# Local attention of one decoder layer handled by pairs of head groups: scores on halves of the array's rows, outputs on halves of its columns

## The chip, the core and the metric

The kernel runs on one core of a Trainium2 chip. A core has TensorE (PE, matmuls and transposes into PSUM), VectorE (DVE), ScalarE (ACT), GpSimd (POOL) and SyncE (SP, which issues DMAs). Each engine takes its instructions in the order in which they are written, and they meet through semaphores. The metric is the device time of one execution in microseconds; less is better.

## What is computed

One step of a two-layer hybrid decoder over a prompt of 1024 tokens and eight samples of 8 tokens. The part that changes is the sliding-window attention of the second layer: 8 query heads of 64 in two groups of 4, one key and value head of 64 for each group, a learned sink for each head, blocks of 128 prompt tokens that see themselves and the block before.

```python
WINDOW = 128   # HQ_D = 8 query heads, HKV_D = 2 key heads, HD_D = 64

def _sink_probs(s, mask, sink):
    s = jnp.where(mask, s, -jnp.inf)
    m = jnp.maximum(jnp.max(s, axis=-1, keepdims=True), sink)
    p = jnp.exp(s - m)
    return p / (jnp.sum(p, axis=-1, keepdims=True) + jnp.exp(sink - m))

def _swa_prompt(q, k, v, sinks):
    ...
    kk = jnp.concatenate([jnp.concatenate([pad, kb[:, :-1]], axis=1), kb], axis=2)
    vv = jnp.concatenate([jnp.concatenate([pad, vb[:, :-1]], axis=1), vb], axis=2)
    s = jnp.einsum('bnqgrd,bnkgd->bngrqk', qb, kk) * (HD_D ** -0.5)
    ...
    p = _sink_probs(s, mask[None, :, None, None], ...)
    o = jnp.einsum('bngrqk,bnkgd->bnqgrd', p, vv)
```

The samples do the same over a cached window of 128 keys and their own 8 tokens. Everything is float32.

## The kernel before

The kernel is a row of stages, one after the other, each a block with a program for every engine and a barrier behind it. Most of its time goes to projections (`pass_of`, lines 327 to 329). The stage in question is one call of `_attend` (line 1431), at line 2821, and stands between `prepare_attention` and the output projection of the mixer.

Its work is cut into 20 **units**. The 16 prompt units are block j = 0 to 7 by head group s = 0 or 1, in the order (0,0), (0,1), (1,0) and so on; the 4 sample units are two sets of four samples by group. A unit is four heads of 128 query rows against W keys (W is 256, and 128 for the first two units; a sample unit is one 128 by 192 tile). It passes through these steps:

- `scores(u)` on PE: four matmuls of a 64-row contraction (line 2778; group 0 lies in partitions 0 to 63 of the operands, group 1 in 64 to 127), into one of two score buffers, each two PSUM banks.
- `peak(u)` on DVE: the mask is added while the scores are copied to SBUF (line 1506), the row maximum is taken (1510), and three small operations make the bias of the exponential (1513 to 1517).
- exponentials on ACT (1574, four with row sums, and 1578 for the sink).
- `norm(u)` on DVE: sum and reciprocal (1534, 1537); with `shared=True` POOL does the multiplication by the reciprocal (1557).
- `turn(u)` on PE: transposes of the probabilities (1472) into banks 4 and 5; ACT copies them to SBUF (1588).
- `outputs(u)` on PE (line 2784): the values of a group are a 128 by 128 tile in which the other group's 64 columns are zero, so both units of a block add into one PSUM bank, 6 or 7 in turn.
- `place(u)` on ACT, after the second unit of a block: the bank is copied to its place (2789, 2810).

What sets the order is written out by hand. PE runs `scores(0)`, `scores(1)` and then for each u `scores(u+2)`, `outputs(u-1)`, `turn(u)`. DVE runs `peak(0)` and then `peak(u+1)`, `norm(u)`. ACT runs exponentials(u), copies(u-1), place(u-2). `scores(u+2)` waits for the exponentials of u (`att_exped`), `turn(u)` for POOL's `att_normed`, `outputs` for ACT's `att_pt_ready`. Probabilities have three buffers (`depth=3`), turned probabilities two. SP's program stores the window's keys and values at the start of the block.

## Time and profile before

| | |
|---|---|
| median of 3 runs | 3163.52 us (3162.08 to 3167.64) |
| the profiled execution | 3164.11 us, its span 3162.3 us |
| PE busy over the span | 3001.6 us (95%) |
| DVE, ACT, POOL busy | 1555.0, 539.7, 1049.9 us |
| the stage of local attention | from 1959.8 to 2057.1 us of the span |
| TensorE's mean granted clock over the span | 0.972 of full speed |

The busy shares are averages over stages that have different limits. A float32 matmul appears as two records in the trace (the transposes as one), so the four score matmuls of a unit are `x8`. Ends of matmul records are modelled; the distance from one group's start to the next group's start is what the group took.

### The profile page before, as it was taken

The page shows a single profiled execution, that of the slowest core. Times are in us where ns is not written, and L with a number is a line of the kernel's source. Part 1 is how long each engine was busy: PE and PEld are TensorE (multiplying, and loading weights), DVE is VectorE, ACT ScalarE, POOL GpSimd, SP SyncE. Part 2 cuts the span into 40 slices and gives each one's busy share as a digit, 9 for nine tenths or more (in the row PEclk, how much of TensorE's full clock was granted, in tenths as well). Part 3 has the DMA queues.
Part 4 walks back from the last instruction along what each step waited for, and adds up shares of the span by engine and source line. Part 5 has one row for each costly group of instructions (what it writes and reads, how often), then busy time and mean ns, then how long its engine had stood idle before and what let it go on. Part 6 is the DMA issues. An engine that isn't in the chain of part 4 may idle for free. (4 is left out here: it accounts for less than half of the span.)

```text
span 3162.3 us, 43894 instructions
## 1 busy us (share of the span) xinstructions
PE 3001.6 (95%) x18191; PEld 2873.6 (91%) x18191; DVE 1555.0 (49%) x1895; ACT 539.7 (17%) x864; POOL 1049.9 (33%) x525
## 2 busy tenths in 40 slices
PE   7989998899999999999999996998989999999999
PEld 6979898789999999998998984698879999999999
DVE  4155734466436346166254446545447526436253
ACT  3101302530000000002111032612431000000000
POOL 3312432034344343343322121333033334334343
PEclk9989999999999999999998997999999999999999
DMA  3111222311111111113101120031411111111112
GB/s 124 47 35 50 75 64 60 134 51 46 42 45 45 42 47 41 52 37 105 49 27 35 35 81 15 1 117 55 145 43 42 42 50 40 41 52 39 48 43 82
DMA packets 274643, 175.95 MB, mean 56 GB/s; under 512 B 15390, under 2 KB 261534, under 8 KB 274526
## 3 DMA queue, kind: packets, MB, share of 16 engines
q1 hardware_dynamic: 265502, 169.83, 17.7%
q10 hardware_dynamic: 9024, 4.46, 0.5%
q8 instruction: 86, 1.41, 0.2%
q14 instruction: 31, 0.25, 0.0%
HBM read 158.00 MB, written 16.27 MB: 55 GB/s over the span
## 5 line engine op out<-in xcount | busy, mean ns | idle before, releaser
L327 PE MATMUL psum<-moving_hi,w_hi 128*128 128x384 f32 (+1 forms) x3888 | 1291.7, 332 | 51.1 <-DVE moving_lo L384 17.8
L328 PE MATMUL psum<-moving_lo,w_hi 128*128 128x384 f32 (+1 forms) x3888 | 1278.1, 329 | 0.0
L329 PE MATMUL psum<-moving_hi,w_lo 128*128 128x384 f32 (+1 forms) x3888 | 1277.9, 329 | 0.0
L289 POOL TENSOR_TENSOR w_hi<-w_raw,one 128x1024 fp32r<-128x1024 f32 (+2 forms) x236 | 404.7, 1715 | 1910.0 <-PE psum L329 1617.8
L327 PEld LDWEIGHTS psum<-moving_hi,w_hi 128*128 128x128 f32 x3888 | 738.9, 190 | 63.5 <-issue 49.3
L328 PEld LDWEIGHTS psum<-moving_lo,w_hi 128*128 128x128 f32 x3888 | 739.1, 190 | 2.0 <-issue 2.0
L329 PEld LDWEIGHTS psum<-moving_hi,w_lo 128*128 128x128 f32 x3888 | 738.1, 190 | 0.0
L294 POOL TENSOR_TENSOR w_lo<-w_raw,w_hi 128x1024 fp32r<-128x1024 f32 (+2 forms) x236 | 573.3, 2429 | 18.5
L368 DVE TENSOR_TENSOR residual<-psum,residual 128x768 f32 x192 | 130.1, 719 | 487.9 <-PE psum L329 487.0
L327 PE MATMUL psum<-hidden_hi,w_hi 128*128 128x384 f32 (+1 forms) x1056 | 344.6, 326 | 3.1 <-DVE hidden_lo L2104 3.1
L329 PE MATMUL psum<-hidden_hi,w_lo 128*128 128x384 f32 (+1 forms) x1056 | 345.1, 327 | 0.0
L328 PE MATMUL psum<-hidden_lo,w_hi 128*128 128x384 f32 (+1 forms) x1056 | 344.6, 326 | 0.0
L2058 ACT ACTIVATE constants<-constants 128x1088 f32<-128x1088 f32 x44 | 49.0, 1113 | 1373.9 <-DVE constants L2091 1373.9
L327 PEld LDWEIGHTS psum<-hidden_hi,w_hi 128*128 128x128 f32 x1056 | 198.2, 188 | 3.6 <-DVE hidden_lo L2104 3.6
L329 PEld LDWEIGHTS psum<-hidden_hi,w_lo 128*128 128x128 f32 x1056 | 198.2, 188 | 0.0
L328 PEld LDWEIGHTS psum<-hidden_lo,w_hi 128*128 128x128 f32 x1056 | 198.2, 188 | 0.0
L2074 DVE TENSOR_TENSOR constants<-psum,work_r 128x768 f32<-128x768 f32 x44 | 42.1, 958 | 218.1 <-PE psum L329 218.1
L2096 DVE TENSOR_TENSOR constants<-psum,constants 128x768 f32<-128x768 f32 x88 | 59.6, 719 | 156.8 <-PE psum L329 156.8
L2102 DVE CAST hidden_hi<-constants 128x1088 f32 x44 | 111.5, 2534 | 6.6 <-DVE constants L2099 2.6
L372 DVE TENSOR_TENSOR work_r<-work_r 128x1088 f32<-128x1088 f32 x40 | 74.6, 1866 | 51.2 <-ACT work_r L377 51.2
L377 ACT ACTIVATE work_r<-residual 128x1088 f32 x40 | 44.6, 1115 | 298.9 <-DVE residual L368 298.9
L2082 DVE TENSOR_SCALAR constants<-constants 128x64 f32<-128x64 f32 x44 | 82.3, 1871 | 0.0
(342 smaller groups left out, 2727.0 us busy)
## 6 DMA issues: line engine op xcount, KB each, us to landing
w_raw<-in_ffn_w_gate SPq DMA_DIRECT2D x44, 512.0 KB, 3.8
w_raw<-in_ffn_w_up SPq DMA_DIRECT2D x44, 512.0 KB, 3.8
w_raw<-in_ffn_w_down SPq DMA_DIRECT2D x48, 384.0 KB, 3.4
w_raw<-in_od_w_in SPq DMA_DIRECT2D x22, 512.0 KB, 3.8
w_raw<-in_ev_w_in SPq DMA_DIRECT2D x20, 512.0 KB, 3.9
w_raw<-in_mem_w_kv SPq DMA_DIRECT2D x16, 512.0 KB, 4.0
work_h<-in_cache_mem_kT SPq DMA_DIRECT2D x4, 2048.0 KB, 8.3
work_h<-in_cache_mem_v SPq DMA_DIRECT2D x4, 2048.0 KB, 13.1
```

The costliest lines, as they stand in the source:

```text
L289: nc.gpsimd.tensor_tensor(hi, raw, ONE.to_broadcast([P, kt * P]), ALU.mult).then_inc(own.sem, 1)
L294: eng.tensor_tensor(lo, raw, hi.bitcast(F32), ALU.subtract).then_inc(w_split.sem, 1)
L327: pe.matmul(out, sh, mh, start=(k == 0), stop=False)
L328: pe.matmul(out, sh, ml, start=False, stop=False)
L329: return pe.matmul(out, sl, mh, start=False, stop=(k == kt - 1))
L368: last = dve.tensor_tensor(x, ps, x, ALU.add)
L372: dve.tensor_tensor(ACC, ACC, SQ[1], ALU.add).then_inc(square_used.sem, 1)
L377: act.activation(SQ[1], X[:, bass.ds(c, 1), :].rearrange("p a b -> p (a b)"), ACT.Square).then_inc(squared.sem, 1)
L2058: act.activation(CONV[t], CONV[t], ACT.Gelu).then_inc(gelued.sem, 1)
L2082: dve.tensor_scalar(SC, SG[:, :, 0:NS], tap(0), tap(3), ALU.mult, ALU.add).then_inc(dve_own.sem, 1)
L2096: last = dve.tensor_tensor(c, ps, c, ALU.mult)
L2102: dve.tensor_copy(hi, C).then_inc(dve_own.sem, 1)
```

## The change

The 20 units become 10 **pairs** (both head groups of one block), run by a new function `_attend_pairs` in place of `_attend` for this call alone. For each pair:

- `scores(p)` issues the eight matmuls of both groups alternately, group 0 on rows 0 to 63 of the array into score buffer 0, group 1 on rows 64 to 127 into score buffer 1. It waits until both units of the pair before have been masked (`pair_masked`).
- `outputs(p)` issues the matmuls of both groups alternately. Each group uses only its own 64 value columns, so that group 0 writes partitions 0 to 63 of the bank, and group 1 partitions 64 to 127; the zero columns are no longer multiplied. The number of matmuls is the same.
- Probabilities, turned probabilities and statistics have four buffers each, all in `Hf`.
- The output copy is on DVE (line 1696 of the changed kernel) and no longer on ACT.
- The orders are: PE `scores(p+1)`, `turn(2p)`, `outputs(p-1)`, `turn(2p+1)`; DVE `peak(2p+2)`, `invert(2p)`, `peak(2p+3)`, `invert(2p+1)`, `place(p-1)`; ACT copies(u), exponentials(u+2).

The sample pairs use the same frame; their scores are not interleaved (all of group 0, then all of group 1), and their output matmuls are the ones of before.

```diff
+def _attend_pairs(nc, g, pairs, room, keep):
...
+    def probs(u):
+        return view(room, (u % 4) * 1024, 4, 256) if units[u].G > 1 else view(room, (u % 4) * 1024, 1, 256)
+    def turned_probs(u):
+        return view(room, (4 + u % 4) * 1024, 2, 4, P)
...
+            def scores(p):
+                if p:
+                    pe.wait_ge(masked.sem, masked.at(2 * p))
+                pairs[p].scores(pe, ps_scores(0), ps_scores(1)).then_inc(scored.sem, 2)
+
+            def turn(u):
+                pe.wait_ge(normed.sem, normed.at(u + 1))
+                if u:
+                    pe.wait_ge(pt_ready.sem, pt_ready.at(u))
...
+            def outputs(p):
+                pe.wait_ge(pt_ready.sem, pt_ready.at(2 * p + 2))
+                if p >= 2:
+                    pe.wait_ge(out_taken.sem, out_taken.at(p - 1))
+                pairs[p].outputs(pe, turned_probs(2 * p), turned_probs(2 * p + 1), 6 + p % 2).then_inc(out_ready.sem, 1)
+            scores(0)
+            for p in range(n):
+                if p + 1 < n:
+                    scores(p + 1)
+                turn(2 * p)
+                if p:
+                    outputs(p - 1)
+                turn(2 * p + 1)
+            outputs(n - 1)
...
+            def peak(u):
...
+                dve.wait_ge(scored.sem, scored.at(u + 1))
+                if u >= 4:
+                    dve.wait_ge(turned.sem, turned.at(u - 3))
+                p = probs(u)[0:r, :, 0:x.W]
+                dve.tensor_tensor(p, ps_scores(u)[0:r, 0:x.G, 0:x.W], x.mask, ALU.add).then_inc(masked.sem, 1)
+                dve.wait_ge(masked.sem, masked.at(u + 1))
...
+            def invert(u):
+                dve.wait_ge(exped.sem, exped.at(u + 1))
+                own(dve.tensor_tensor(stat(u, 4), stat(u, 4), stat(u, 3), ALU.add))
+                dve.reciprocal(stat(u, 5), stat(u, 4)).then_inc(inverted.sem, 1)
+
+            def place(p):
+                dve.wait_ge(out_ready.sem, out_ready.at(p + 1))
+                dst, src = pairs[p].place(6 + p % 2)
+                dve.tensor_copy(dst, src).then_inc(out_taken.sem, 1)
+            peak(0)
+            peak(1)
+            for p in range(n):
+                for u in (2 * p, 2 * p + 1):
+                    if u + 2 < 2 * n:
+                        peak(u + 2)
+                    invert(u)
+                if p:
+                    place(p - 1)
+            place(n - 1)
...
+            exponentials(0)
+            exponentials(1)
+            for u in range(2 * n):
+                take_turned(u)
+                if u + 2 < 2 * n:
+                    exponentials(u + 2)
...
-        def scores(pe, ps):
+        def scores(pe, *ps):
             for i in range(4):
-                last = pe.matmul(ps[:, i, 0:W], OT[r, 4 + i, a:a + P], KD[r, first:first + W], start=True, stop=True)
+                for s in range(2):
+                    r = slice(64 * s, 64 * s + 64)
+                    last = pe.matmul(ps[s][:, i, 0:W], OT[r, 4 + i, a:a + P], KD[r, first:first + W], start=True, stop=True)
...
-                last = pe.matmul(PS[:, bank, :], VD[:, first // P + kt, s, :], pt[:, kt, :, :].rearrange("p a b -> p (a b)"),
-                                 start=(s == 0 and kt == 0), stop=(s == 1 and kt == n - 1), skip_group_check=True)
+                for s, pt in enumerate((pt0, pt1)):
+                    r = slice(64 * s, 64 * s + 64)
+                    last = pe.matmul(PS[r, bank, :], VD[:, first // P + kt, s, r], pt[:, kt, :, :].rearrange("p a b -> p (a b)"),
+                                     start=(kt == 0), stop=(kt == n - 1), skip_group_check=True)
...
-    run(_attend, nc, g, [prompt_unit(j, s) for j in range(NBLK) for s in range(2)] + [sample_unit(bt, s) for bt in range(2) for s in range(2)],
-        64 ** -0.5, Hf, keep=window, depth=3, shared=True)
+    run(_attend_pairs, nc, g, [prompt_pair(j) for j in range(NBLK)] + [sample_pair(bt) for bt in range(2)], Hf, window)
```

POOL's program is unchanged in kind: it waits for the reciprocals of a unit and multiplies its probabilities.

The order on PE in the middle of the prompt blocks, before; line 2778 is the scores, 2784 the outputs, 1472 the transposes. These six rows come once for every unit.

```order
L2778 MATMUL psum<-work_r,residual 128x256 [waits att_exped]
L2778 MATMUL psum<-work_r,residual 128x256 x3
L2784 MATMUL psum<-work_h,work_r 128x512 [waits att_pt_ready]
L2784 MATMUL psum<-work_h,work_r 128x512
L1472 MATMUL psum<-ident,work_h 128x128 [waits att_pt_ready,att_normed]
L1472 MATMUL psum<-ident,work_h 128x128 x7
```

The scores of unit u+2 and the outputs of u-1 stand between the transposes of u-1 and those of u. The same engine and place in the changed kernel (2931 scores, 1646 transposes, 2939 outputs), one pair:

```order
L2931 MATMUL psum<-work_r,residual 128x256 [waits pair_masked]
L2931 MATMUL psum<-work_r,residual 128x256 x7
L1646 MATMUL psum<-ident,work_h 128x128 [waits pair_pt_ready,pair_normed]
L1646 MATMUL psum<-ident,work_h 128x128 x7
L2939 MATMUL psum<-work_h,work_r 64x512 [waits pair_out_taken,pair_pt_ready]
L2939 MATMUL psum<-work_h,work_r 64x512 x3
L1646 MATMUL psum<-ident,work_h 128x128 [waits pair_pt_ready,pair_normed]
L1646 MATMUL psum<-ident,work_h 128x128 x7
```

The scores of both groups of a pair now stand together behind the second transposes of the pair before it, and nothing but the outputs stands between the two sets of transposes.

The order on DVE in the middle of the prompt blocks, before (1506 to 1517 are `peak`, 1534 and 1537 `norm`), one unit:

```order
L1506 TENSOR_TENSOR work_h<-psum,constants 128x1024 [waits att_turned,att_scored]
L1510 TENSOR_REDUCE small<-work_h 128x4 [waits dve_own]
L1513 TENSOR_TENSOR small<-small,constants 128x4 [waits dve_own]
L1515 TENSOR_TENSOR small<-small,columns 128x4 [waits dve_own]
L1517 TENSOR_TENSOR small<-small,columns 128x4 [waits dve_own]
L1534 TENSOR_TENSOR small<-small 128x4 [waits att_exped]
L1537 RECIPROCAL small<-small 128x4 [waits dve_own]
```

In the changed kernel, from the reciprocals of a pair's first unit to the mask of the next pair (1677 to 1686 `peak`, 1690 and 1691 `invert`, 1696 `place`):

```order
L1690 TENSOR_TENSOR work_h<-work_h 128x4 [waits pair_exped]
L1691 RECIPROCAL work_h<-work_h 128x4 [waits dve_own]
L1677 TENSOR_TENSOR work_h<-psum,constants 128x1024 [waits pair_turned,pair_scored]
L1680 TENSOR_REDUCE work_h<-work_h 128x4 [waits pair_masked]
L1682 TENSOR_TENSOR work_h<-work_h,constants 128x4 [waits dve_own]
L1683 TENSOR_TENSOR work_h<-work_h,columns 128x4 [waits dve_own]
L1686 TENSOR_TENSOR work_h<-work_h,columns 128x4 [waits dve_own]
L1690 TENSOR_TENSOR work_h<-work_h 128x4 [waits pair_exped]
L1691 RECIPROCAL work_h<-work_h 128x4 [waits dve_own]
L1696 COPY residual<-psum 128x4x128 [waits pair_out_ready]
L1677 TENSOR_TENSOR work_h<-psum,constants 128x1024 [waits pair_turned,pair_scored]
```

Each reciprocal still stands behind the `peak` of a unit two further on (one further on before), and the copy of the outputs has come in behind the second reciprocals.

## Rows read from the trace of the kernel before

**Rows 1.** The page: busy time of each engine over the span.

```profile
PE 3001.6 (95%) x18191; PEld 2873.6 (91%) x18191; DVE 1555.0 (49%) x1895; ACT 539.7 (17%) x864; POOL 1049.9 (33%) x525
```

**Rows 2.** Windows: length; PE, PEld, DVE, ACT, POOL busy; granted clock; DMA.

```profile
1966.10:1978.50 12.40, 12.40 (x29) 8.00 (x30) 6.68 (x16) 6.06 (x21) 2.49 (x3) 0.50 0.10 21
1979.00:2034.00 55.00, 55.00 (x238) 35.45 (x237) 37.88 (x83) 43.22 (x135) 21.83 (x12) 1.00 0.00 1
```

**Rows 3.** Timeline of PE in the stage: start, duration (us), operation, records.

```profile
1959.81 3.06 PE L2778 MATMUL psum<-work_r,residual 64*128 64x128 f32 x16 [10.19 <-PEq L2635]
...
1969.80 1.11 PE L1472 MATMUL psum<-ident,work_h 128*128 128x128 f32 x4
1970.84 3.78 PE L2778 MATMUL psum<-work_r,residual 64*128 64x256 f32 x8
1974.55 2.07 PE L2784 MATMUL psum<-work_h,work_r 128*128 128x512 f32 x2
...
1981.86 1.99 PE L2778 MATMUL psum<-work_r,residual 64*128 64x256 f32 x8
1983.78 1.98 PE L2784 MATMUL psum<-work_h,work_r 128*128 128x512 f32 x4
1985.60 1.04 PE L1472 MATMUL psum<-ident,work_h 128*128 128x128 f32 x8
1986.57 1.99 PE L2778 MATMUL psum<-work_r,residual 64*128 64x256 f32 x8
```

**Rows 4.** Timeline of DVE in the stage.

```profile
1969.90 1.22 DVE L1506 TENSOR_TENSOR work_h<-psum,constants 128x1024 f32<-128x1024 f32 x1 [3.46 <-PE psum L2778]
...
1983.89 1.22 DVE L1506 TENSOR_TENSOR work_h<-psum,constants 128x1024 f32<-128x1024 f32 x1 [0.50 <-PE psum L2778]
...
1986.40 0.16 DVE L1513 TENSOR_TENSOR small<-small,constants 128x4 f32<-128x4 f32 x1
...
1987.06 0.18 DVE L1537 RECIPROCAL small<-small 128x4 f32<-128x4 f32 x1
```

**Rows 5.** Timeline of POOL in the stage.

```profile
1987.32 1.90 POOL L1557 TENSOR_TENSOR work_h<-work_h,small 128x1024 f32<-128x1024 f32 x1 [1.95 <-DVE small L1537]
```

**Rows 6.** Timeline of ACT: copies, last record of the exponentials, the stage's end.

```profile
1986.67 1.08 ACT L1588 ACTIVATE work_h<-psum 128x512 f32<-128x512 f32 x2 [0.72 <-PE psum L1472]
...
1989.98 0.20 ACT L1578 ACTIVATE small<-small 128x4 f32<-128x4 f32 x1
...
2056.80 0.28 ACT L2810 ACTIVATE residual<-psum 128x128 f32<-128x128 f32 x1 [2.72 <-PE psum L2804]
```

**Rows 7.** Timeline of PE where other stages use parts of the array.

```profile
243.09 0.71 PE L1159 MATMUL psum<-work_r 64*128 64x128 f32 x8
...
293.03 1.99 PE L1200 MATMUL psum<-constants,residual 32*128 32x512 f32 x8
...
608.42 1.93 PE L1942 MATMUL psum<-work_h,work_r 128*32 128x256 f32 x32
```

**Rows 8.** Windows, columns as in rows 2: PE idle and busy beside the granted clock.

```profile
1899.40:1903.50 4.10, 4.10 (x13) 4.10 (x14) 4.07 (x3) 0.00 (x0) 1.61 (x1) 0.50 0.00 0
1904.00:1912.00 8.00, 8.00 (x50) 8.00 (x49) 7.96 (x4) 3.69 (x4) 2.55 (x1) 1.00 0.00 0
1950.00:1954.50 4.50, 0.00 (x0) 0.00 (x0) 4.47 (x13) 1.74 (x3) 0.00 (x0) 1.00 0.00 0
1955.00:1959.60 4.60, 0.00 (x0) 0.00 (x0) 4.37 (x22) 0.00 (x0) 0.00 (x0) 0.50 0.00 0
```

**Rows 9.** Timeline of POOL and DVE where the first sample unit is masked.

```profile
2034.40 1.89 POOL L1557 TENSOR_TENSOR work_h<-work_h,small 128x1024 f32<-128x1024 f32 x1 [2.81 <-DVE small L1537]
...
2035.02 0.36 DVE L1506 TENSOR_TENSOR work_h<-psum,constants 128x192 f32<-128x192 f32 x1 [0.69 <-PE psum L2799]
...
2035.80 0.52 DVE L1523 SCALAR_TENSOR_TENSOR small<-small,columns 128x1 f32<-128x1 f32 x1
...
2039.84 0.16 DVE L1523 SCALAR_TENSOR_TENSOR small<-small,columns 128x1 f32<-128x1 f32 x1
```

119 lines of the change are left out of this document (97 added, 22 removed).

## The prediction

> **What bounds the kernel now.** The page first: PE is busy for 3001.6 us, 95% of the span [rows 1], so what matters in any stage is whether PE waits there. The change touches one stage alone. On PE's timeline its first scores start at 1959.81 [rows 3], on ACT's its last output copy ends at 2056.80 + 0.28 = 2057.08 [rows 6]: the stage takes **97.3 us**, 3% of the span. The next view is the windows. From 1966.1 to 1978.5 PE is busy throughout at a granted clock of 0.50 (1.2 GHz), and from 1979 to 2034 it is busy for 55.00 of 55.00 us at 1.00 (2.4 GHz) [rows 2]. DVE works for 69% of the second window, ACT for 79%, POOL for 40%. So PE bounds this stage once the clock is up, with none of the others far below it.
>
> PE's timeline gives the price of a unit there: scores from 1981.86 to 1983.78 (1.92 us), outputs to 1985.60 (1.82), eight transposes to 1986.57 (0.97) [rows 3]. A unit is 4.71 us, a pair 9.42. At the low clock the same work takes twice as long: scores 1974.55 - 1970.84 = 3.71, four transposes 1970.84 - 1969.80 = 1.04 (so 2.08 for eight), and half of a unit's outputs 2.07 against 1.98 for all of them at the high one [rows 3].
>
> For the sum the stage falls into three parts, by the masks on DVE: to the mask of unit 2 at 1969.90, **10.1 us**; from there to the mask of the first sample unit (16) at 2035.02 [rows 4, 9], seven pair periods in **65.1 us**; and the tail to 2057.08, **22.1 us**.
>
> **What a shared array gives.** No row of the stage shows two parts of the array at work together, but other stages do. Eight records of 32x512 that alternate between two row groups take 1.99 us [rows 7], as long as four of 128x512 in this stage (1.98) [rows 3]: two at a time, in half the time each. Thirty-two records of 128x256 on four column groups take 1.93 us [rows 7], where eight of 64x256 that don't alternate take 1.99 [rows 3]: four at a time. The nearest in form are eight records of 64x128 that alternate between the halves of the rows, in 0.71 us [rows 7], where eight transposes of that width need 1.04 [rows 3]: 1.5 times, with short streams. The bounds for the new scores (16 records) are thus 1.92 us and 3.84 at the high clock, and for the new outputs (8 records) 1.9 and 3.8. I take 1.92 and 1.9, since the rows with streams of 256 and 512 columns are the nearest. PE's work for a pair falls from 9.42 to 1.92 + 1.9 + 2 x 0.97 = 5.76 us.
>
> **What the new order costs.** That saving would count if PE still had something to do. I follow one pair from the mask of its first unit, at time 0, with the order of the two engines as shown above.
>
> - DVE: from a mask to the multiplication on POOL there are 1987.32 - 1983.89 = 3.43 us, and the next DVE operation can start about 3.25 after the mask did, between the start of the reciprocal (3.17) and its end (3.35) [rows 4, 5]. The first unit: POOL starts at 3.43 and ends at 3.43 + 1.90 = 5.33. The second mask starts at 3.25, its reciprocals free POOL at 3.25 + 3.43 = 6.68, and POOL ends at 8.58.
> - PE: the scores of this pair ended at -0.1. `turn(2p)` waits for POOL, until 5.4. PE therefore stands idle for **5.5 us** in each pair. Before, the scores of the unit after next and the outputs stood in that place.
> - At the high clock: transposes 5.4 to 6.4, outputs to 8.3, wait for POOL's second multiplication, second transposes 8.7 to 9.65, scores of the next pair to 11.6, next mask at **11.7**.
> - ACT: a unit's copies and exponentials take 1990.18 - 1986.67 = 3.5 us [rows 6]. Copies at 6.5 to 7.5, exponentials to 10.0, the second set to 13.6; the sums are asked for at 11.7 + 3.1 and later. It hides.
> - The output copy on DVE: bounds are the mask of a 128x512 region, no more than half of 1.22 plus overhead, some 0.7, and the 0.54 that a copy of that size takes on ACT (1.08 for two) [rows 4, 6]. It runs from 8.4 to 9.1, while DVE would wait until 11.7. It costs nothing, and what ACT is rid of was not on the path either; without that idle stretch it would cost 0.7 a pair, 6 us in all.
>
> The loop closes through two `peak` and `invert` on DVE, POOL, one set of transposes and the scores, and its length doesn't depend on how many buffers there are: the four buffers lift a wait that isn't the last one. So even with the array shared and the clock high a pair takes 11.7 us against 9.42 before.
>
> **The clock.** PE is idle from 1950; until 1954.5 the clock stays at 1.00, and from 1955 it is 0.50 [rows 8]. It comes back only after work: PE busy from 1899.4 to 1903.5 at 0.50, and at 1.00 from 1904 [rows 8], some 4.2 us of work. In this very stage it took from 1966.1 to 1978.5 [rows 2]. An idle stretch of 5.5 us in every pair is as long as the one after which it fell. I expect each burst to begin at 1.2 GHz and to be back after about 4.2 us, at 9.6: transposes 5.4 to 7.5; outputs, 2.1 us of them at half speed and 0.85 at full, to 10.45; second transposes to 11.4; scores to 13.35; mask at 13.45. With a return after 5.5 us it would be 14.1. I take **13.6 us**.
>
> **A shared port.** The mask and maximum of the second unit now lie beside POOL's multiplication of the first in every pair (3.25 to 5.7 against 3.43 to 5.33). In the trace a mask beside POOL shows no cost: at 2035.02, with POOL busy from 2034.40 to 2036.29, 0.36 us for 192 columns, in proportion to 1.22 for 1024. But the small operation at 2035.80 took 0.52 us where the same line takes 0.16 at 2039.84, and it ended with POOL's [rows 9]. The Trainium skill (SBUF — State Buffer, "SBUF: two separate sides") says that a VectorE operation with two SBUF inputs and a GpSimd operation exclude each other for the whole instruction; by that rule the row at 2035.80 is such a wait, and the trace agrees. In the loop above the small operations start at 3.25 + 2.5 = 5.75, 0.4 us after POOL's end, so the sum holds nothing for it. If POOL ran later, at most 0.4 us a pair would come on top, 3 us in all.
>
> **The sum.** Head: scores(0) now come before both masks, but shared; the second mask ends at about 1964.6 as before, the 16 records of scores(1) take 3.71 at the low clock, mask of unit 2 at 1968.4 instead of 1969.90: **-1.5**. Seven periods: the first with half-sized units at the low clock, 6.7 + 1.1 + 1.04 + 3.71 = 12.5; six of 13.6 = 81.6; 0.6 more for the sample scores, which aren't shared; together 94.7 against 65.1: **+29.6**. Tail: the last prompt pair and two sample pairs pass through the same loop with short operations (sample units need little of each engine, but their matmuls aren't shared and they wait in pairs): first transposes after 3.5, then 2.1 + 3 + 1.3 + 2.5 to the second sample pair's mask at 12.6, then 15 for two sets of outputs at a low clock: 27 to 28 against 22.1, **+5**. Sum +33.1 us on the profiled execution's 3164.1, which lies 0.6 above the median of the three runs; on the median it gives **3197 us**.
>
> **The rivals.**
>
> - *The clock stays high.* For: from 1979 on it held for the rest of the prompt work. Against: PE never paused there. Periods of 11.7: -1.5 + (11 + 6 x 11.7 + 0.6 - 65.1 = 16.7) + 1 = +16, **3180**.
> - *The clock stays low for the whole stage.* For: 12.4 us of this stage's work without a break didn't raise it [rows 2]. Against: a shared array does more at once. Period 5.4 + 2.08 + 3.75 + 2.08 + 3.71 + 0.1 = 17.1: -1.5 + (12.8 + 102.6 + 1.8 - 65.1 = 52.1) + 13 = +64, **3227**.
> - *The array isn't shared*, so the change doesn't do what it says: outputs 3.8 and scores 3.84. Against: three kinds of rows [rows 7]. Period 5.4 + 0.97 + 3.8 + 0.97 + 3.84 + 0.1 = 15.1 at the high clock and about 17.2 with a low start: -1.5 + (16 + 103.2 + 1.2 - 65.1 = 55.3) + 8 = +62, **3225**.
> - *Faster: PE's halved work is what counts.* If PE ran ahead (if the scores of the next pair were there before DVE asks for them), the busiest engine would set the pace: DVE with 2 x 3.3 + 0.7 = 7.3 us a pair, 2.1 less than now, 8 pairs: -17 us, **3147**. It decides once the loop is shorter than 9.42; it would have to be 2.3 us shorter than I read it at the high clock. Against it stands the order: the scores are queued on PE behind `turn(2p+1)`, which waits for reciprocals that DVE takes behind two masks of the current pair. The Trainium skill (TensorEngine Tiling (Array Packing), "Theoretical Speedup") gives up to 2 times for a contraction of at most 64; by that rule alone PE would be at 5.8 us and this rival right; the trace agrees on the array, and says nothing for the loop.
>
> **How the numbers follow.** Forecast with the clock falling and rising in each pair 0.58; clock high 0.12; clock low throughout 0.14; array not shared 0.08; faster 0.04; 0.04 for a mixture that ends within the band. What a measurement of this kernel can tell from no change is about 0.2%, 6 us. The likeliest case alone spans 3188 to 3208 (periods of 12.5 to 14.5, tail +3 to +8). The range reaches to the high clock's 3180, less 2 for its tail, and to the low clock's 3227 and 3 for the port: **3178 to 3230**. Faster 0.04, same 0.03, slower 0.93.
>
> **What would show it.** In the changed kernel: PE idle of about 5.5 us before the first transposes of each pair, put down to POOL (1557's successor) or its queue; masks of the pairs' first units 13 to 14 us apart; 16 score records in about 1.9 us at the high clock and 3.7 at the low; granted clock between 0.6 and 0.9 over the stage; DVE idle for 4 to 6 us before each pair's first mask, ended by PE's scores; the output copy on DVE inside that idle time. The prediction is wrong if the masks are less than 9.4 us apart, if `turn(2p)` doesn't wait for POOL, or if another stage changes by more than 2 us.

## The result, and the profile after

The changed kernel takes **3201.8 us** (median of 4 runs, 3198.9 to 3204.0) against 3163.7 for the kernel before on the same chip (4 runs, 3162.1 to 3167.6). The ratio is 1.0118, with a 95% interval of 1.0100 to 1.0136: 1.2% slower, some 38 us. 3197 us had been predicted. The profiled execution has a span of 3197.1 us, 34.8 more than before.

The page of the changed kernel, its span and busy times, beside [rows 1]:

```profile
span 3197.1 us, 43874 instructions
PE 2990.4 (94%) x18191; PEld 2862.6 (90%) x18191; DVE 1559.8 (49%) x1905; ACT 535.1 (17%) x854; POOL 1049.4 (33%) x525
```

PE is busy 11.2 us less than before, and the span is 34.8 us longer. Fewer busy microseconds in a longer span are time in which PE waits. The view of waits says for what. Here it is for PE from 1960 to 2091, the stage of local attention (engine and line, what it waited for, us in total, times, the longest):

```profile
PE psum L1646 <- POOL work_h L1714: 46.1, 11, 5.4
PE psum L2931 <- DVE work_h L1677: 2.7, 1, 2.7
```

The transposes wait 11 times for POOL's multiplication, 46.1 us in all. Before, PE's waits inside this stage came to 4.8 us, 3.2 of them ahead of the third scores and 1.6 in the sample units, none in the middle blocks.

The timeline of PE over one pair in the middle (start, duration, operation, records, and in brackets the idle time before, with what ended it), which answers to [rows 3]:

```profile
2012.78 1.97 PE L1646 MATMUL psum<-ident,work_h 128*128 128x128 f32 x8 [5.44 <-POOL work_h L1714]
2014.68 2.90 PE L2939 MATMUL psum<-work_h,work_r 128*64 128x512 f32 x8
2017.51 1.09 PE L1646 MATMUL psum<-ident,work_h 128*128 128x128 f32 x8
2018.53 2.00 PE L2931 MATMUL psum<-work_r,residual 64*128 64x256 f32 x16
2025.96 1.97 PE L1646 MATMUL psum<-ident,work_h 128*128 128x128 f32 x8 [5.43 <-POOL work_h L1714]
```

The first transposes of the pair take 1.97 us, the second ones 1.09: the same eight records, at the two levels of the clock. The scores of both groups, 16 records, take 2.00 us, where eight took 1.99 [rows 3]. Then PE stands still for 5.43 us.

The timelines of DVE and of POOL over the same pair, which answer to [rows 4, 5]:

```profile
2007.39 1.23 DVE L1677 TENSOR_TENSOR work_h<-psum,constants 128x1024 f32<-128x1024 f32 x1 [2.26 <-PE psum L2931]
2010.57 0.18 DVE L1691 RECIPROCAL work_h<-work_h 128x4 f32<-128x4 f32 x1
2010.66 1.21 DVE L1677 TENSOR_TENSOR work_h<-psum,constants 128x1024 f32<-128x1024 f32 x1
2017.63 0.69 DVE L1696 COPY residual<-psum 128x512 f32<-128x512 f32 x1 [3.63 <-PE psum L2939]
2020.58 1.23 DVE L1677 TENSOR_TENSOR work_h<-psum,constants 128x1024 f32<-128x1024 f32 x1 [2.26 <-PE psum L2931]
```

```profile
2010.83 1.90 POOL L1714 TENSOR_TENSOR work_h<-work_h 128x1024 f32<-128x1024 f32 x1 [7.57 <-DVE work_h L1691]
```

Read the two as a ring: the mask at 2007.39 leads to POOL at 2010.83 (3.44 later), POOL ends at 2012.73, PE's transposes start at 2012.78, the scores at 2018.53, and the next pair's mask at 2020.58. DVE in its turn is idle for 3.63 us before the copy and 2.26 us behind it: neither PE nor DVE is busy throughout, and each waits for the other, with POOL between them.

The windows of the changed kernel (length; PE, PEld, DVE, ACT, POOL busy; granted clock; DMA), the whole stage first, then its five pairs from 1994.7 on, then three pieces of one pair:

```profile
1960.20:2090.90 130.70, 81.11 (x396) 51.60 (x396) 60.18 (x146) 58.09 (x194) 30.61 (x20) 0.71 0.04 10
1994.70:2061.20 66.50, 39.41 (x204) 23.68 (x204) 34.76 (x75) 34.85 (x111) 18.93 (x10) 0.77 0.00 1
2018.00:2020.50 2.50, 2.50 (x22) 1.83 (x20) 0.32 (x1) 2.15 (x8) 0.00 (x0) 1.00 0.00 0
2020.60:2025.90 5.30, 0.00 (x0) 0.00 (x0) 5.09 (x9) 1.54 (x7) 1.89 (x1) 0.77 0.00 0
2026.10:2028.00 1.90, 1.90 (x10) 1.57 (x12) 0.95 (x6) 0.04 (x1) 0.73 (x1) 0.50 0.00 0
```

The stage takes 130.75 us (1960.19 to 2090.94) in place of 97.27, so 33.5 of the span's 34.8 us are here. In its steady part PE is busy for 59% of the time, DVE for 52%. The last three rows follow the clock through a pair: 1.00 during the scores, falling in the idle stretch, 0.50 when work resumes.

### The profile page after: what moved, and what is told of

It is laid out like the page before. It is cut to its first block and busy times, and to the rows that moved or that the text cites. A ratio compares the mean times of both kernels' runs of the same rounds, so it can differ in the third digit from the quotient of the medians.

```text
span 3197.1 us, 43874 instructions
## 1 busy us (share of the span) xinstructions
PE 2990.4 (94%) x18191; PEld 2862.6 (90%) x18191; DVE 1559.8 (49%) x1905; ACT 535.1 (17%) x854; POOL 1049.4 (33%) x525
```

## The experiments

The theory (**the ring**): the time went up because PE has nothing independent to do between a pair's scores and the transposes that follow them in its queue, so that it waits 5.4 us in each pair, and because the clock falls in that wait. The rivals: the wait is there because buffers are short; the POOL multiplication or the copy on DVE is what costs; the array isn't really shared and PE pays elsewhere; the clock alone does it. Where a run has several rounds, the ratio to the kernel before on the same chip is given with its 95% interval. Where a kernel has one run, its profiled span stands beside the 3197.1 of the changed kernel. All that lies outside this stage took from 3060.7 to 3069.4 us in the profiled executions of the kernels shown here, so a few microseconds between two spans say nothing of the stage. They are read from the stage itself, and even there one order differs by 3 us between executions (see e11).

**e1: put the missing work into the gap.** The changed kernel, with the scores issued one pair further ahead, six probability buffers in place of four (the masks run further ahead), the exponentials of u+3 ahead of the copies of u, and the output copy of a pair one place later.

```diff
-        return view(room, (u % 4) * 1024, 4, 256) ...
+        return view(room, (u % 6) * 1024, 4, 256) ...
...
             scores(0)
+            scores(1)
             for p in range(n):
-                if p + 1 < n:
-                    scores(p + 1)
+                if p + 2 < n:
+                    scores(p + 2)
                 turn(2 * p)
...
             for u in range(2 * n):
+                if u + 3 < 2 * n:
+                    exponentials(u + 3)
                 take_turned(u)
-                if u + 2 < 2 * n:
-                    exponentials(u + 2)
```

> The changed kernel with the scores one pair further ahead on PE: scores(0), scores(1), then for each pair scores(p+2), turn(2p), outputs(p-1), turn(2p+1), with six buffers for probabilities and statistics, exponentials three units ahead of the copies on ACT, and the output copy two pairs behind on DVE. The array is shared as in the changed kernel. My theory (the pair's loop runs through DVE, POOL, the second transposes and the scores queued behind them): with the scores no longer behind that wait, the busiest engine sets the pace, DVE with 2 x 3.26 + 0.69 = 7.2 or ACT with 7.0 us, say 7.6 a pair instead of 13.2; PE has 5.8 us of work in it and gaps under 2 us, so the clock stays at 1.00 for most of the stage. Stage 8.6 + 7 x 7.6 + 23 = 85 us against 97.3 before: 3151 us, ratio 0.996. Rival (the loss is in the shared array itself, in drains between the ways of using it, or in the clock that falls whatever the order): a pair stays at 12 us or more and the time at 3190 or more.

Measured: **3152.9 us**, ratio 0.9959 (0.9946 to 0.9973): 0.4% faster than before, and 49 us faster than the changed kernel. A window over five pairs, and PE and DVE in one of them:

```profile
1981.40:2017.30 35.90, 29.63 (x205) 18.97 (x204) 33.87 (x75) 33.39 (x107) 17.73 (x11) 1.00 0.01 1
```

```profile
2009.86 1.06 PE L1646 MATMUL psum<-ident,work_h 128*128 128x128 f32 x8 [0.22 <-ACT work_h L1736]
2010.86 1.94 PE L2942 MATMUL psum<-work_h,work_r 128*64 128x512 f32 x8
2013.26 1.06 PE L1646 MATMUL psum<-ident,work_h 128*128 128x128 f32 x8 [0.47 <-ACT work_h L1736]
```

```profile
2003.12 1.22 DVE L1678 TENSOR_TENSOR work_h<-psum,constants 128x1024 f32<-128x1024 f32 x1
2010.22 1.21 DVE L1678 TENSOR_TENSOR work_h<-psum,constants 128x1024 f32<-128x1024 f32 x1
```

Before its transposes PE waits 0.2 to 0.6 us in the middle pairs, where it waited 5.4 (and 0.4 to 1.1 before scores, for the masks), the clock is 1.00 throughout, and DVE is busy for 94% of the window. Masks are 7.10 us apart (2010.22 - 2003.12). PE's eight output records take 1.94 us and its 16 score records 2.00, so the array is shared by rows and by columns as the change says. The ring theory gave this; a theory that puts the cost on the shared array, on POOL or on the copy could not, since all three are still there. Which of the three moves in the order (scores, exponentials, output copy) it takes isn't told apart. The stage takes 85.0 us (1956.16 to 2041.14) against 97.3 before.

**e11: is it the buffers alone?** e1 changes buffers and order together. Here the changed kernel has the six buffers, and its order is left as it is.

```diff
-        return view(room, (u % 4) * 1024, 4, 256) ...
+        return view(room, (u % 6) * 1024, 4, 256) ...
...
-                if u >= 4:
-                    dve.wait_ge(turned.sem, turned.at(u - 3))
+                if u >= 6:
+                    dve.wait_ge(turned.sem, turned.at(u - 5))
```

> The changed kernel with six instead of four buffers for probabilities and statistics, order and waits as they are (the buffers of e1_ahead without its order). My theory: no buffer is waited for in the loop, so the time is that of the changed kernel, 3199 to 3204 (ratio 1.011 to 1.013). If the gain of e1_ahead came from the buffers, it is near 3152.

Measured: 3200.3 us, ratio 1.0116 (1.0086 to 1.0147), the changed kernel's own. Two more buffers alone are worth nothing. Whether the order of e1 would gain as much with four wasn't run.

This trace is also a second view of the changed kernel's order, and it is not the same to the microsecond. PE waits 5.43 us for POOL in each full pair again, but the outputs behind that wait take longer:

```profile
2010.51 3.68 PE L2939 MATMUL psum<-work_h,work_r 128*64 128x512 f32 x8
```

The five full sets of outputs take 3.43 to 3.68 us here and 2.44 to 3.32 in the changed kernel's trace: the clock comes back later. The seven periods are 95.5 us against 92.4, and the stage is 133.7 us against 130.75, while the rest of the kernel took 5.7 us less. So 3 us of the stage are the spread of one order.

**e2: how much of it is the clock?** The changed kernel with ten more records of 128x512 on PE (five matmuls of constants) in each pair's gap, so that PE isn't idle. Their results aren't used.

```diff
                     scores(p + 1)
+                if 1 <= p < 9:
+                    if p >= 3:
+                        pe.wait_ge(out_taken.sem, out_taken.at(p - 2))
+                    for i in range(5):
+                        pe.matmul(PS[:, 6 + (p - 1) % 2, :], g.ONES[:, :], g.CST[:, 0:512], start=True, stop=True)
                 turn(2 * p)
```

> The changed kernel with five extra 128x512 matmuls on PE in each of pairs 1 to 8, ahead of the first transposes, into the output bank that the following outputs overwrite. They fill the 5.5 us in which PE waits for POOL (5 x 0.95 = 4.8 us at the high clock) and their result isn't used. My theory (loop and clock each have their part): the granted clock stays at 1.00 from about the third pair on, and a pair takes the loop's length at that clock, 11.7 to 12.1 us instead of 13.2 to 13.5, still over the 9.42 of before; total 3184 to 3192. Rival (the clock is the whole loss): with the clock high a pair comes to 9.4 us or less and the total to 3164 or less. Rival (the clock costs nothing, since the loop hides it): total unchanged at 3202.

Measured: **3186.5 us**, ratio 1.0072 (1.0057 to 1.0087). A window over five pairs, and PE over one:

```profile
1987.90:2046.50 58.60, 52.42 (x255) 27.85 (x255) 34.79 (x75) 34.54 (x111) 18.93 (x10) 1.00 0.00 1
```

```profile
2016.74 1.09 PE L1646 MATMUL psum<-ident,work_h 128*128 128x128 f32 x8 [0.94 <-POOL work_h L1719]
2019.99 1.09 PE L1646 MATMUL psum<-ident,work_h 128*128 128x128 f32 x8 [0.29 <-POOL work_h L1719]
2022.94 4.56 PE L1662 MATMUL psum<-constants,ones 128*128 128x512 f32 x10
2028.44 1.09 PE L1646 MATMUL psum<-ident,work_h 128*128 128x128 f32 x8 [0.94 <-POOL work_h L1719]
```

A kernel that does *more* on PE is 15 us faster than the one that does less. A pair takes 11.70 us (2028.44 - 2016.74), which is what the prediction worked out for the ring at the high clock, and PE still waits 0.94 us for POOL behind its extra 4.56. So the 38 us fall into two parts: some 22 (3186.5 against 3164.7) are the ring at a high clock, and some 15 are the clock. By the stage, which takes 119.8 us here, they are 22.5 and 11 (14 against e11's stage). About 3 of the 22 are the extra matmuls' own: in the sample pairs they are longer than PE's wait, and the transposes start 4.29 us after the mask in both (2050.85 and 2061.14) instead of 3.45 and 2.04.

**e4: does POOL's multiplication of the second unit count?** POOL does the multiplication of each second unit twice, the first time into a spare place.

```diff
+                if u % 2:
+                    spare = view(room, 9216 + 1024 * (u // 2 % 2), 4, 256) ...
+                    nc.gpsimd.tensor_tensor(spare[...], p, stat(u, 5)..., ALU.mult)
                 nc.gpsimd.tensor_tensor(p, p, stat(u, 5)..., ALU.mult).then_inc(normed.sem, 1)
```

> The changed kernel with POOL's multiplication done twice for the second unit of each pair (1.9 us more, the first result goes to a spare region). My theory: POOL's second multiplication ends at 10.5 instead of 8.6 us after the pair's first mask, where the outputs on PE end at 10.1 to 10.6 by the trace of the changed kernel (2041.27 + 3.2 against a mask at 2033.99). At the low start of the burst most of the 1.9 us is therefore covered: a pair grows by 0 to 0.5 us and the total by 0 to 4, to 3202 to 3206. If instead POOL's second multiplication is what PE waits for longest (the loop as it stands at the high clock), a pair grows by 1.9 us and the total by 13 to 15, to 3216.

Measured in one run: 3198.7 us, a little below the 3202 to 3206 expected; span 3196.9 against 3197.1. The timeline of POOL, and of PE where it waits for it:

```profile
2027.79 1.89 POOL L1716 TENSOR_TENSOR work_h<-work_h 128x1024 f32<-128x1024 f32 x1 [1.36 <-DVE work_h L1691]
2029.64 1.89 POOL L1717 TENSOR_TENSOR work_h<-work_h 128x1024 f32<-128x1024 f32 x1
```

```profile
2018.03 1.09 PE L1646 MATMUL psum<-ident,work_h 128*128 128x128 f32 x8 [0.48 <-POOL work_h L1717]
```

Of 1.89 us more on POOL in each pair, 0.3 to 0.5 us reach PE as a wait in the later pairs (1.0 and 1.2 in the first two), and the masks of the late pairs are 13.55 us apart, inside the 13.4 to 13.7 of the changed kernel. The seven periods together are 96.5 us, against 92.4 in the changed kernel and 95.5 in e11, so the cost is 1 to 4 us in all; the total doesn't show it, since the rest of the kernel took 4.2 us less. On the ring it had been priced at 13 to 15. With the clock as it falls in the changed kernel, of POOL's two multiplications only the first lies on the ring. At the high clock the second one lies on it too: in e2 the second transposes wait 0.29 us for it, as the prediction's loop at the high clock had it.

**e3: alternate or not?** The changed kernel, with all matmuls of group 0 ahead of those of group 1, in the scores and in the outputs.

```diff
-            for i in range(4):
-                for s in range(2):
+            for s in range(2):
+                for i in range(4):
...
-            for kt in range(n):
-                for s, pt in enumerate((pt0, pt1)):
+            for s, pt in enumerate((pt0, pt1)):
+                for kt in range(n):
```

> The changed kernel with the same matmuls on the same halves of the array, but all of group 0 and then all of group 1, for scores and outputs, so that neighbours don't alternate. If alternation is what lets two halves work together, 16 score records take 3.84 us at the high clock instead of 1.92 and 8 output records 3.8 instead of 1.9 (and twice that at the low clock); with both on the path between POOL and the next mask, a pair takes 16.5 to 18.5 us, total 3225 to 3240. If the halves work together in any order, or never did, the total stays at 3202.

Measured in one run: 3202.7 us, span 3200.9, where 3225 to 3240 had been expected. This is a miss. PE's timeline:

```profile
2022.37 2.96 PE L2931 MATMUL psum<-work_r,residual 64*128 64x256 f32 x16
...
2032.65 2.63 PE L2939 MATMUL psum<-work_h,work_r 128*64 128x512 f32 x8
...
2080.47 1.94 PE L2939 MATMUL psum<-work_h,work_r 128*64 128x512 f32 x8
```

The 16 score records take 2.96 us. Alternating they take 2.00, and one behind the other they would take 2 x 1.92 = 3.84 [rows 3]. The outputs take 1.94 us where the clock is at 1.00 (2080.47), the same as the alternating ones in e1; the 2.63 are a set that starts at the low clock, as the 2.90 above. So two halves can overlap even when their matmuls aren't alternated, the scores in part and the outputs in full, and "not alternated" is not the same as "not shared". From the mask of unit 2 to that of the first sample unit it is 97.1 us against 92.4, and from the first scores (1957.33) to the mask of unit 2 (1968.77) 11.4 against 8.6. The whole stage, to 2095.51, is 138.2 us against 130.7. The 7.5 us more (4.4 against e11's stage) are a third or less of what a wholly serial array had been priced at; the span shows only 3.8 of them, since the rest of the kernel took 3.6 us less in this execution.

**e7: the outputs on the whole width again.** The changed kernel, with the output matmuls of before (128 columns, half of them zero).

```diff
-                    r = slice(64 * s, 64 * s + 64)
-                    last = pe.matmul(PS[r, bank, :], VD[:, first // P + kt, s, r], ...
-                                     start=(kt == 0), stop=(kt == n - 1), ...)
+                    last = pe.matmul(PS[:, bank, :], VD[:, first // P + kt, s, :], ...
+                                     start=(s == 0 and kt == 0), stop=(s == 1 and kt == n - 1), ...)
```

> The changed kernel with one part undone: outputs on all 128 columns with the zero halves, as before, so only the scores share the array. The outputs stand between the two sets of transposes, for the most part at the low clock, so they should take 3.8 at 2.4 GHz and up to 5 with a low start instead of 2.9 to 3.3. My theory: 1.5 to 2 us more in each pair, 11 to 15 in all: 3213 to 3217. If PE's wait for POOL's second multiplication still hid them, the total would stay at 3202.

Measured in one run: 3209.6 us, a little under the 3213 to 3217 expected; span 3207.8, so 10.7 over the changed kernel. PE, the shortest and the longest set of outputs of the prompt pairs:

```profile
2033.01 4.12 PE L2938 MATMUL psum<-work_h,work_r 128*128 128x512 f32 x8
...
2047.13 5.59 PE L2938 MATMUL psum<-work_h,work_r 128*128 128x512 f32 x8
```

The five full sets of outputs take 4.1 to 5.6 us here, 4.9 in the mean, instead of 2.4 to 3.3, 3.0 in the mean. That is 1.9 us more, what the steady high clock gives as well (2 x 1.9 against 1.94). The seven periods are 101.1 us instead of 92.4 (95.5 in e11), and the five with a full set of outputs are 1.0 to 1.6 us longer each. So the sharing of the outputs does save 1.0 to 1.6 us a pair, and it doesn't get near to the 5.4 us of wait that the order costs.

**e5: the copy on VectorE.** The kernel *before*, with nothing changed but the output copy, from ACT to DVE.

```diff
+            def place(u):
+                if shared and u >= 0 and units[u].last:
+                    dve.wait_ge(out_ready.sem, out_ready.at(u + 1))
+                    units[u].place(dve, 6 + units[u].bank).then_inc(out_taken.sem, 1)
...
                 norm(u)
+                place(u - 2)
```

> The kernel before with one part of the change: the output copy of local attention on DVE instead of ACT (behind the reciprocals of the unit two further on). Nothing else differs. My theory: neither engine is on the path while PE is busy without a break in this stage, so the time stays within 2 us of the kernel before (ratio 0.9994 to 1.0006). Rival (the copy on DVE delays the masks): a pair would grow by up to 0.7 us, 6 us in all, ratio 1.002.

Measured: 3163.2 us, ratio 0.9997 (0.9988 to 1.0007). The copy costs nothing under the old order. No run puts it back on ACT under the new one; there its 0.69 us lie between two idle stretches of DVE, of 3.63 and 2.26 us.

**e6 and e10: the sharing without the new order.** The kernel before with half-width output matmuls, issued for both units of a block together after the second one. Units, scores and DVE's and ACT's programs stay. In e10 the scores also wait for the mask of u (the point at which the score buffer is free) instead of its exponentials.

```diff
+                if shared:
+                    if u % 2:
+                        pe.wait_ge(pt_ready.sem, pt_ready.at(u + 1))
...
+                        units[u].outputs(pe, turned_probs(u - 1), turned_probs(u), 6 + units[u].bank).then_inc(out_ready.sem, 2)
+                    return
...
+                for e, pt in enumerate((pt0, pt1)):
+                    c = slice(64 * e, 64 * e + 64)
+                    last = pe.matmul(PS[c, bank, :], VD[:, first // P + kt, e, c], ...
```

The line that e10 has besides:

```diff
-                    pe.wait_ge(exped.sem, exped.at(u - 1))
+                    pe.wait_ge(masked.sem, masked.at(u - 1)) if shared else pe.wait_ge(exped.sem, exped.at(u - 1))
```

> The kernel before with another part of the change alone: the outputs of both head groups together, alternating on the two halves of the array's columns, in the old order of units (scores two units ahead, one group at a time). PE's work for a pair becomes 3.84 + 1.9 + 1.94 = 7.7 us instead of 9.42; DVE has 6.5, ACT 7.5. If the sharing is good by itself and only the order of the changed kernel loses, a pair takes 7.7 to 8.2 us and the total falls by 8 to 12 us: 3153 to 3157, ratio 0.9967. If the sharing doesn't pay outside a row of matmuls (drains, waits for both units), the time is 3162 or more.

> The old order of units with outputs shared by columns (e6_old_order_columns), and one wait changed: the scores of unit u+2 wait until unit u is masked and no longer until its exponentials are done. In e6 that wait held PE for 0.45 to 1.1 us a pair and the clock fell again twice; a pair took 8.96 us where the clock was up. If the wait on ACT is what kept the gain of the columns small, a pair now takes 7.7 to 8.3 us with PE nearly without a pause, and the total falls to 3153 to 3158. If the clock's low start (until 1995.8 instead of 1978.6) is the larger part, the total stays above 3159.

Measured: e6 3162.8 us, ratio 1.0000 (0.9991 to 1.0009), where a fall by 8 to 12 us had been expected if the sharing is good by itself, and 3162 or more if it doesn't pay: the hoped-for gain isn't there. e10 3162.7 us, ratio 0.9990 (0.9975 to 1.0006). The windows of e10:

```profile
1966.70:1994.50 27.80, 27.80 (x76) 17.19 (x76) 14.75 (x35) 14.30 (x46) 8.35 (x5) 0.50 0.02 5
1995.00:2033.60 38.60, 35.71 (x186) 23.37 (x185) 27.99 (x62) 34.81 (x106) 15.14 (x8) 1.00 0.00 1
```

and PE in each of them:

```profile
1989.33 3.68 PE L2798 MATMUL psum<-work_h,work_r 128*64 128x512 f32 x8
...
2008.39 1.94 PE L2798 MATMUL psum<-work_h,work_r 128*64 128x512 f32 x8
```

In the second window a pair takes 8.44 us (masks at 2005.24, 2013.68, 2022.11 and 2030.55) against 9.42, so the saving is there while the clock is high. But the clock stays at 0.50 until 1994.5, where it rose after 1978.5 before [rows 2]: 16 us more at half speed. The mask of unit 2 also comes 3.5 us sooner after the stage's first scores (6.64 us against 10.09), as the scores no longer wait for exponentials. These gains and the loss at the low clock come out even: the seven periods are 68.3 us against 65.1, and the stage is 96.8 against 97.3. In e6 a pair takes 8.96 us at the high clock, since its scores wait for exponentials, and in its profiled execution (3169.7 us, near the top of its 11 runs, which go from 3157.2 to 3170.0) the clock fell twice more:

```profile
1989.35 1.99 PE L2785 MATMUL psum<-work_r,residual 64*128 64x256 f32 x8 [0.90 <-ACT small L1585]
1991.27 3.52 PE L2793 MATMUL psum<-work_h,work_r 128*64 128x512 f32 x8
```

**e12: is it the long low stretch that eats e10's gain?** e10, with eight more records of 128x512 on PE ahead of the first transposes. Their results aren't used.

```diff
+                if shared and u == 0:
+                    for i in range(4):
+                        pe.matmul(PS[:, 7, :], g.ONES[:, :], g.CST[:, 0:512], start=True, stop=True)
                 turn(u)
```

> The old order with outputs shared by columns and the wait on the mask (e10_columns_mask_wait), with four extra 128x512 matmuls whose result isn't used ahead of the first transposes. In e10 a pair took 8.44 us once the clock was up (9.42 before), and yet the stage was as long as before, with the clock at 0.50 until 1994.6 instead of 1978.6, though PE was busy from 1966.7 on. If that long low stretch is what eats the gain, the extra matmuls (4 x 1.87 us at the low clock, 1.2 of it in a wait) bring the clock up some 10 us or more earlier, and the total falls by 3 to 8 us against e10, to 3155 to 3160. If the clock stays low as long as in e10, they cost their own 5 to 6 us and the total is 3167 or more.

Measured: 3166.6 us, ratio 1.0009 (1.0000 to 1.0018), no gain. Windows:

```profile
1974.50:1984.00 9.50, 7.59 (x34) 4.51 (x33) 5.35 (x9) 5.96 (x20) 2.32 (x2) 1.00 0.00 0
1984.60:1997.80 13.20, 13.20 (x35) 7.36 (x33) 6.78 (x17) 7.61 (x23) 3.79 (x2) 0.50 0.01 2
```

With the extra matmuls the clock is up at 1974.5, 10.7 us after the stage's first scores (36 in e10), but it falls again at 1984.6, 0.8 us after a wait of 1.91 us for POOL, and is low for another 13.2 us. So the filler buys one high stretch and pays with its own 5.5 us (1970.34 to 1975.88) and a second low one. The run doesn't say what e10 would give at a clock that stays up.

**e8 and e9: further along e1's way.** e8 is e1 with the sample pairs shared too: alternating scores, half-width outputs. e9 is e8 with one and two extra matmuls of 128x512 behind the first two sets of scores, whose results aren't used.

```diff
-            for s in range(2):
-                r = slice(64 * s, 64 * s + 64)
-                for b in range(4):
+            for b in range(4):
+                for s, r in enumerate(R2):
                     pe.matmul(ps[s][:, 0, 0:WIN], QZ[r, bt, b, :], KC[r, bt * 4 + b, :], start=(b == 0), stop=(b == 3))
...
-                    last = pe.matmul(PS[:, bank, b * 32:(b + 1) * 32], VC[:, bt * 4 + b, s, :], ...
+                    last = pe.matmul(PS[r, bank, b * 32:(b + 1) * 32], VC[:, bt * 4 + b, s, r], ...
```

and in e9:

```diff
             scores(0)
+            filler(1, 6)
             scores(1)
+            filler(2, 7)
```

> The kernel with the scores one pair further ahead (e1_ahead), and the sample pairs sharing the array too: their scores alternate by group, their output matmuls use one half of the columns for each group and alternate. Twenty score records took 2.1 us and twenty output records 2.9 to 3.6 for each of the two sample pairs; I expect 1.2 and 1.6 to 2. The tail from the first sample mask (24 us) should shorten by 3 to 5 us if PE is what it waits for, total 3148 to 3150. If the tail is a chain of latencies through DVE, ACT and POOL, less than 2 us.

> The kernel with scores one pair further ahead and shared sample pairs (e8_ahead_samples), with three extra 128x512 matmuls whose result isn't used: one behind scores(0) and two behind scores(1), where PE waited 2.7 and 4.6 us for the masks at the low clock. If what keeps the clock at 0.50 in the first 20 us is the idle time between the first groups, it comes up about 10 us earlier (near 1970 instead of 1984), and the groups of the first pairs that PE then does in half the time save 4 to 7 us: 3140 to 3142, ratio 0.992. If DVE and ACT set the pace of those pairs anyway, less than 2 us, or up to 2 us lost where an extra matmul at the low clock (1.9 us) stands ahead of scores that could have started.

Measured: e8 **3146.0 us**, ratio 0.9943 (0.9930 to 0.9957); e9 **3144.1 us**, ratio 0.9933 (0.9908 to 0.9959). PE's sample scores in e8, and where e9's scores of the third pair find the clock:

```profile
2017.69 1.16 PE L2958 MATMUL psum<-work_r 64*128 64x128 f32 x16 [0.41 <-DVE work_h L1678]
```

```profile
1968.77 2.05 PE L1656 MATMUL psum<-constants,ones 128*128 128x512 f32 x4
1973.40 2.00 PE L2939 MATMUL psum<-work_r,residual 64*128 64x256 f32 x16 [2.58 <-DVE work_h L1683]
...
1979.97 3.79 PE L2939 MATMUL psum<-work_r,residual 64*128 64x256 f32 x16 [0.95 <-DVE work_h L1683]
```

The stage is 78.6 us in e8 and 76.8 in e9. e8's gain over e1 is 6.4 us of the stage, 7 by the two medians and 5 by the two ratios, the upper end of the 3 to 5 expected or somewhat more. e9's filler raised the clock at once (2.00 for the scores at 1973.40), and it fell again for those at 1979.97; it came out above the 3140 to 3142 expected (1.8 us of the stage where 4 to 7 had been hoped for), and its gain over e8 in the total is within the uncertainty. e8, without unused matmuls, is the version to keep: it beats the kernel before and the changed one.

## Why the prediction was right

The forecast was 3197 us and 1.1% slower; 3201.8 came, inside its likeliest case (3188 to 3208). Its steps, in its own order:

- **The shared array** (1.92 and 1.9 us at the high clock): 16 score records took 2.00 us of record, 1.92 from start to start (e1 and e2), and eight output records 1.94 in e1. Right. Reading it from other stages' rows [rows 7] with the longest streams was the right choice; the ones with 64x128 would have said 1.5 times. One row of the stage did show two parts at work, which the prediction denied: the first 16 score records, which don't alternate, took 3.06 us at the low clock [rows 3], and the same work alternated takes 2.08 in the changed kernel. Serial it would be some 3.8, an estimate from the 3.78 of eight records twice as long.
- **The wait of 5.5 us before the first transposes**: 5.43, put down to POOL. Right; e11 shows that it doesn't come from the buffers, and e1 that another order takes it away.
- **The ring of 11.7 us at the high clock**: e2 shows 11.70.
- **The clock falls and returns in every pair, 13.6 us**: it does. The seven periods are 12.64, 13.23, 12.72, 13.19, 13.41, 13.54 and 13.68, together 92.4 us against 94.7 predicted. The term is 2.3 us too large for this trace, and 0.8 too small for e11's, 95.5 with the same order: how much work it takes until the clock is back differs (outputs of 2.44 to 3.68 us in the two, where 2.95 was assumed). The term lies between the two traces; how near one execution comes to it is chance.
- **POOL, ACT and the copy hide**: e4 shows it for POOL's second multiplication (1 to 4 us of a possible 13 to 15). The copy took 0.69 us inside an idle stretch, as worked out (0.7). For ACT no run varies it alone.
- **The shared port**, for which the sum held nothing: in the prompt pairs no small operation is held up. It happens once, in the tail, to the row below, which takes 1.31 us where the same line takes 0.16 at 2061.99, and which ends with POOL's multiplication (2062.71 to 2064.60). PE's next wait for POOL isn't lengthened by it, since the second transposes start behind the outputs without a wait:

```profile
2063.31 1.31 DVE L1685 SCALAR_TENSOR_TENSOR work_h<-work_h,columns 128x1 f32<-128x1 f32 x1
```

- **The head, -1.5**: 8.61 us to the mask of unit 2 (1968.80 - 1960.19) against 10.1, just that.
- **The tail, +5**: this term was mis-sized. From 2061.21 the stage runs to 2090.94, 29.7 us against 22.1: **+7.6**. To the second sample pair's mask it was 11.0 us where 12.6 was predicted (its pieces add up to 12.4), and from there 18.7 where 15 was. The prediction counted two sets of outputs at a low clock in that last piece; there are three, since those of the last prompt pair (3.63 us) stand there too, ahead of the two sample pairs'. These are at 0.50 from 2084.0 on:

```profile
2074.61 3.63 PE L2939 MATMUL psum<-work_h,work_r 128*64 128x512 f32 x8
2088.70 1.91 PE L2963 MATMUL psum<-work_h,work_r 128*128 128x32 f32 x8
```

The two errors, -2.3 and +2.6, cancel in the profiled execution: +33.5 us against a sum of +33.1. That closeness is luck. With e11's stage the sum of the same terms is +36.5, since the tail's +7.6 is there as well and the periods are not short; that gives 3200 us, still inside the likeliest case. Of the 5 us by which the median lies above the forecast, 3 are the spread of executions (the profiled one, 3198.85, was the fastest of its four) and 1.3 lie outside the stage.

Of the signs that the prediction named, the granted clock of the stage (0.71, 0.6 to 0.9 named) and PE's wait for POOL came as told. The masks are 12.6 to 13.7 us apart, at the lower edge of the 13 to 14, and DVE's idle time is 5.9 us a pair, of which the copy leaves 2.26 right before the mask (4 to 6 named).

Of the rivals, *the clock stays high* was made real in e2: 3186 against the 3180 that it gave. Its loop was right, and its sum too small by some 6 us: 1 in the first period, at the low clock, and 5 in the tail (28.2 us against 22.1 + 1), where some 3 are the extra matmuls' own and the clock is down again before 2070. *PE's halved work is what counts* is the interesting one. The prediction gave it the condition that PE run ahead, a pace of 7.3 us set by DVE, and 3147 us. Once the order lets PE run ahead (e1), the pace is 7.10, DVE is busy for 94%, and the time is 3153, or 3146 with the samples shared. The mechanism was correct, and the condition decided. The Trainium skill (TensorEngine Tiling (Array Packing), "Theoretical Speedup") gives up to 2 times for a contraction of at most 64. The rows agree on the array (1.92 us for what took 3.84), and what the stage made of it was 0.74 times the speed in one order and 1.14 times in another (97.3 us over 130.75 and over 85.0).

What stays **open**: e6 and e10 save 0.5 to 1 us in each pair at the high clock and nothing in the total that can be told from noise. Their records say that the clock stayed low for longer. Why it does so while PE is busy isn't shown by any run, and e12, which was to take the low stretch away, got a second one instead.

## What to carry to other kernels

When a change makes the busiest engine's work shorter, write down what stands on that engine between the moment an item is handed to the others and the moment it comes back. Here two items moved together, and the independent work that had filled that time (the scores of the unit after next, the outputs of the one before) stood behind the wait instead of ahead of it; a few lines that issue scores and exponentials a round earlier, with the buffers for it, turned 1.2% slower into 0.4% faster (0.6% with the samples shared too). And a faster engine that waits can lose its clock: price its work after each wait at the low level first.

## What the runs showed of the hardware

- **Halves of the array overlap without being alternated.** Sixteen score records take 2.00 us alternated, 2.96 in two blocks of eight (e3), and would take 3.84 in a row, an estimate of 2 x 1.92. Eight output records show no difference: 1.94 us in two blocks of four (e3, 2080.47) and alternated (e1).
- **A busy PE at half clock for 27.8 us.** In e10 PE was busy for 27.80 of 27.80 us at a granted clock of 0.50, and only then did it rise. Before, it was 12.4 us of full-width outputs, scores and transposes [rows 2]; in e12, with 128x512 matmuls on the whole array from 1970.34 on, it was up at 1974.5. The Trainium skill (TensorE: Matmul & The Clock Gate, "What's actually happening") says that the throttled state is the default and that activity releases it. These rows don't fit it as long as busy time in the trace is taken for activity: an engine as busy as it can be stayed low in one kernel and came up in another. What makes the difference isn't told apart here.
- **The clock also falls behind short waits, and the length of the wait doesn't decide it.** In e12 it fell at 1984.6, 0.8 us behind a wait of 1.91 us. In one execution of e6 PE waited 1.13 us twice, and the clock fell behind the first and held behind the second; it also fell near 1991, where PE's latest wait had been 0.90. In e1 it held at 1.00 from 1981.4 to 2017.3 with waits of 0.2 to 1.1 us in every pair, and in e2 with one of 0.94. No run here settles what decides. The two of e6:

```profile
1999.95 2.08 PE L2785 MATMUL psum<-work_r,residual 64*128 64x256 f32 x8 [1.13 <-ACT small L1585]
2001.96 3.49 PE L2793 MATMUL psum<-work_h,work_r 128*64 128x512 f32 x8
...
2010.56 1.99 PE L2785 MATMUL psum<-work_r,residual 64*128 64x256 f32 x8 [1.13 <-ACT small L1585]
2012.48 1.94 PE L2793 MATMUL psum<-work_h,work_r 128*64 128x512 f32 x8
```

- **More work, less time.** e2's ten extra records (4.56 us of PE) in each of eight pairs made the changed kernel 15 us faster.
